# Differential attention: four PSUM banks for the scores, one pair of banks for the output products woven into it

## The edit

Scores of the differential attention go to banks 4, 5, 0 and 1 in turn, and a score matmul waits for the piece two pairs back instead of one. Products 26 to 29 all use banks 2 and 3, each starting after the product before it has been added to `xt`; one attention step is put ahead of the start of each of products 27 to 29. Product 30 goes back to banks 0 and 1 and first waits for all score pieces to have been read.

```diff
--- before.py
+++ after.py
@@ -458,6 +458,10 @@
             return st[:, 10, (n % 2) * HALF:(n % 2 + 1) * HALF]
 
         K_HI_NA = (11, 16)
+
+        def dif_bank(p):
+
+            return (4, 5, 0, 1)[p % 4]
 
         def key_parts(kind, c):
 
@@ -703,7 +707,7 @@
         @block.tensor
         def _(pe):
             def product(stack, l, n, hi, lo, chunks=KC, k0=0, before_chunk=None, between=(), after_output=False,
-                        read=None, reads=()):
+                        read=None, reads=(), free=None, bank=None):
 
 
 
@@ -716,7 +720,7 @@
 
                 pe.wait_ge(w_split.handle, w_split.at(stack, l, w_index + 1))
 
-                pe.wait_ge(taken.handle, taken.at(stack, l, n - 1))
+                pe.wait_ge(taken.handle, taken.at(stack, l, n - 1 if free is None else free))
                 i, at = 0, [(2 * b + 1) * 3 * chunks // max(1, len(between)) // 2 for b in range(len(between))]
                 for k in range(chunks):
                     if before_chunk:
@@ -728,7 +732,7 @@
                                     work()
                             i += 1
                             for h in range(2):
-                                last = pe.matmul(ps[:, 2 * j + h, :], w[:, w_slot, (w_k + k) * P:(w_k + k + 1) * P],
+                                last = pe.matmul(ps[:, (2 * j if bank is None else bank) + h, :], w[:, w_slot, (w_k + k) * P:(w_k + k + 1) * P],
                                                  part[:, k0 + k, h * HALF:(h + 1) * HALF],
                                                  start=(k == 0 and w is w_hi and part is hi),
                                                  stop=(k == chunks - 1 and w is w_lo))
@@ -790,10 +794,10 @@
                             cols = slice(piece[0] * P, (piece[-1] + 1) * P)
                             for j in range(2):
                                 p, rows = state["p"], slice(HD * j, HD * (j + 1))
-                                if p >= 2:
-
-                                    pe.wait_ge(biased.handle, biased.at(stack, l, p0 + p - 1))
-                                pe.matmul(ps[:, 4 + j, 0:len(piece) * P], st[rows, 4 + t, n * P:(n + 1) * P],
+                                if p >= 4:
+
+                                    pe.wait_ge(biased.handle, biased.at(stack, l, p0 + p - 3))
+                                pe.matmul(ps[:, dif_bank(p), 0:len(piece) * P], st[rows, 4 + t, n * P:(n + 1) * P],
                                           st[rows, 18 + t, cols], start=True, stop=True).then_inc(scored.handle, 1)
                                 state["p"] += 1
                         return
@@ -1086,8 +1090,13 @@
                 pe.wait_ge(r_out.handle, r_out.at(1, l, NB))
                 steps = attention(1, l, "dif", 0, 0, 0,
                                   lambda t, kt: st[:, 10 + kt // 2, (kt % 2) * HALF + t * P:(kt % 2) * HALF + (t + 1) * P], P)
-                for n in range(26, 31):
-                    product(1, l, n, in_hi, in_lo, chunks=4, between=share("dif", steps, n - 26))
+                for n in range(26, 30):
+                    first, *rest = share("dif", steps, n - 26)
+                    if n > 26:
+                        first()
+                    product(1, l, n, in_hi, in_lo, chunks=4, between=rest if n > 26 else [first] + rest, free=n, bank=2)
+                pe.wait_ge(biased.handle, biased.at(1, l, ad["pieces"]))
+                product(1, l, 30, in_hi, in_lo, chunks=4, between=share("dif", steps, 4))
                 product(1, l, 31, in_hi, in_lo, chunks=4)
 
                 product(1, l, 32, in_hi, in_lo, chunks=4, k0=4, before_chunk=chunk_wait(1, l, 4))
@@ -1605,11 +1614,11 @@
                 dve.tensor_tensor(to, ps[:, 2 * j:2 * j + 2, :].rearrange("p a b -> p (a b)"), rfac[:, :], ALU.mult
                                   ).then_inc(taken.handle, 1)
 
-            def add_to_x(stack, l, n, c):
+            def add_to_x(stack, l, n, c, bank=None):
 
                 dve.wait_ge(done.handle, done.at(stack, l, n + 1))
                 last = dve.tensor_tensor(xt[:, c, :], xt[:, c, :],
-                                         flat(ps, 2 * (n % 2), 2), ALU.add)
+                                         flat(ps, 2 * (n % 2) if bank is None else bank, 2), ALU.add)
                 last.then_inc(taken.handle, 1)
 
             def split_lo(stack, l, base, source, scale=None, chunks=range(KC)):
@@ -1750,7 +1759,7 @@
 
                             dve.sem_inc(dve_step)
                             a, w = (piece[0] - tiles[0]) * P, len(piece) * P
-                            dve.tensor_tensor_reduce(exp_buffer(kind, m)[:, a:a + w], ps[:, 4 + j, 0:w],
+                            dve.tensor_tensor_reduce(exp_buffer(kind, m)[:, a:a + w], ps[:, dif_bank(state["p"]) if kind == "dif" else 4 + j, 0:w],
                                                      bias(n, t if kind == "dif" else t + j)[:, a:a + w], -SCALE, first,
                                                      ALU.add, ALU.min, negm[:, n % 2, i:i + 1]).then_inc(biased.handle, 1)
                             state["p"] += 1
@@ -2190,7 +2199,7 @@
                 for c in range(2, KC - 1):
                     for work in share("dif", steps, c - 2):
                         work()
-                    add_to_x(1, l, 24 + c, c)
+                    add_to_x(1, l, 24 + c, c, bank=2 if c < 6 else None)
                 dve.wait_ge(mixed_out.handle, mixed_out.at(1, l, NB))
                 split_lo(1, l, 0, lambda c: st[:, c, :], chunks=range(4, 8))
                 add_to_x(1, l, 31, 7)
```

## The computation

```python
def diff_attention(q, k, v, lam):          # q,k: (B,S,H,2,d)  v: (B,S,H,2d); S=1024, H=4, d=64
    for i in range(S // Q_BLOCK):          # Q_BLOCK = 128: eight rounds
        qb, kb, vb = q[:, q0:kend], k[:, :kend], v[:, :kend]      # causal: kend = q0 + 128
        s = jnp.einsum('bqhjd,bkhjd->bhjqk', qb, kb).astype(jnp.float32) * scale
        s = s - slopes[None, :, None, None, None] * dist
        s = jnp.where(dist >= 0, s, -jnp.inf)
        p = jax.nn.softmax(s, axis=-1)
        a = p[:, :, 0] - lam * p[:, :, 1]
        outs.append(jnp.einsum('bhqk,bkhe->bqhe', a.astype(vb.dtype), vb))
...
        ret = jax.nn.silu(rg) * ret                   # retention, width 512
        dif = (rmsnorm_2(dif, diff_norm[l]) * (1.0 - lam_init)).reshape(B, S, DIFF_V_W)
        mix = jnp.concatenate([ret, dif], axis=-1)
        h = h + mix @ w_out[l]                        # (1024 x 1024) @ (1024 x 1024)
```

## Where the time went without the edit

| what | value |
|---|---|
| time, median of 3 runs | 3519.69 us (3516.09 to 3520.6) |
| the profiled execution's own time | 3522.63 us |
| its span | 3520.8 us |
| TensorE matmul busy | 3419.0 us (97%) |
| TensorE weight load busy | 2763.0 us (78%) |
| VectorE busy | 1953.6 us (55%) |
| ScalarE busy | 993.0 us (28%) |
| GpSimd busy | 1479.4 us (42%) |
| granted TensorE clock, mean | 0.989 |

### Profiler output for the unedited kernel

The page is one execution under the profiler, slowest core; times in us unless marked ns, Lnnn a source line. Parts: engine busy times, 40 slices in busy tenths (PEclk is TensorE's granted clock), DMA queues, the critical chain, the costliest instruction groups (busy, mean ns, idle before and its releaser), DMA issues.

```text
span 3520.8 us, 42509 instructions
## 1 busy us (share of the span) xinstructions
PE 3419.0 (97%) x16504; PEld 2763.0 (78%) x16504; DVE 1953.6 (55%) x2935; ACT 993.0 (28%) x1863; POOL 1479.4 (42%) x960
## 2 busy tenths in 40 slices
PE   8999999999999999999999999999999999999997
PEld 7887788887788888567888888888875778888885
DVE  5668545668546233778555642331447675555315
ACT  2220342130343001555333320110026543333102
POOL 4425324425314433106555535544330275554443
PEclk9999999999999999999999999999999999999998
DMA  4112103102101111103222252111110122223322
GB/s 151 43 48 59 57 19 90 42 31 77 63 13 42 48 48 38 41 7 108 90 84 78 84 197 84 55 53 48 37 60 7 43 107 90 84 78 132 142 74 77
DMA packets 72812, 240.24 MB, mean 68 GB/s; under 512 B 21952, under 2 KB 22336, under 8 KB 66240
## 3 DMA queue, kind: packets, MB, share of 16 engines
q1 hardware_dynamic: 50112, 205.54, 17.4%
q10 hardware_dynamic: 22528, 32.31, 2.9%
HBM read 196.94 MB, written 41.68 MB: 68 GB/s over the span
## 4 chain that ended last, share of the span: by engine, by line
PE 84%; DVE 12%; ACT 2%; issue 2%; DMA 0%; ACTq 0%; DVEq 0%
PE ps L731 48%; PE ps L1127 23%; PE ps L863 4%; DVE st L1911 2%; PE ps L846 2%; PE ps L796 2%; PE ps L817 2%; DVE st L1629 1%; DVE space_hi L1753 1%; DVE xt L1611 1%; DVE in_lo L1623 1%; PE ps L753 1%; PE ps L880 1%; DVE in_lo L1620 0%; ACT st L1232 0%
## 5 line engine op out<-in xcount | busy, mean ns | idle before, releaser
L612 POOL TENSOR_TENSOR w_hi<-w_raw,ones_r 128x512 fp32r<-128x512 f32 x364 | 457.6, 1257 | 1620.1 <-PE ps L731 1588.7
L1127 PE MATMUL ps<-sl_r,sl_r 128*128 128x512 f32 x3696 | 846.2, 391 | 6.6 <-DVE sl_r L2224 6.5
L1127 PEld LDWEIGHTS ps<-sl_r,sl_r 128*128 128x128 f32 x3696 | 697.2, 189 | 154.1 <-DVE sl_r L2224 8.2
L731 PE MATMUL ps<-in_hi,w_hi 128*128 128x512 f32 x2176 | 698.8, 403 | 30.7 <-DVE st L1605 10.8
L731 PE MATMUL ps<-in_hi,w_lo 128*128 128x512 f32 x2176 | 681.4, 394 | 0.0
L731 PE MATMUL ps<-in_lo,w_hi 128*128 128x512 f32 x2176 | 678.9, 393 | 0.0
L615 POOL TENSOR_TENSOR w_lo<-w_raw,w_hi 128x512 fp32r<-128x512 f32 x364 | 528.4, 1452 | 28.5
L731 PEld LDWEIGHTS ps<-in_hi,w_hi 128*128 128x128 f32 x2176 | 395.7, 190 | 138.4 <-issue 54.2
L731 PEld LDWEIGHTS ps<-in_lo,w_hi 128*128 128x128 f32 x2176 | 409.0, 189 | 90.7 <-issue 4.4
L731 PEld LDWEIGHTS ps<-in_hi,w_lo 128*128 128x128 f32 x2176 | 406.7, 189 | 92.0 <-issue 6.0
L731 PE MATMUL ps<-sl_r,w_hi 128*128 128x512 f32 x1408 | 376.6, 389 | 0.2
(11 more groups left out here) (207 smaller groups left out, 3432.4 us busy)
## 6 DMA issues: line engine op xcount, KB each, us to landing
w_raw<-w_in SPq DMA_DIRECT2D x184, 512.0 KB, 3.5
raw_pair<-w_ffn SPq DMA_DIRECT2D x44, 1024.0 KB, 4.9
hid_kept<-sl SPq DMA_DIRECT2D x44, 512.0 KB, 2.6
sl<-hid_kept SPq DMA_DIRECT2D x44, 512.0 KB, 8.7
x_put_away<-xt SPq DMA_DIRECT2D x16, 512.0 KB, 7.7
xt<-x_put_away SPq DMA_DIRECT2D x16, 512.0 KB, 5.9
xt<-x_in ACTq DMA_DIRECT2D x8, 512.0 KB, 7.9
space_lo<-c_alibi ACTq DMA_DIRECT2D x2, 2048.0 KB, 7.9
```

Of the source, the lines that this page charges most:

```text
L612: pool.tensor_tensor(w_hi[:, j, cols], w_raw[:, j, cols], ones[:, 0:1].broadcast_to([P, HALF]), ALU.mult).then_inc(pool_own, 1)
L731: last = pe.matmul(ps[:, 2 * j + h, :], w[:, w_slot, (w_k + k) * P:(w_k + k + 1) * P], part[:, k0 + k, h * HALF:(h + 1) * HALF], start=(k ...
L1127: last = pe.matmul(ps[:, to[name], :], ring(sl_r, p, wp[w])[:, k * P:(k + 1) * P], half_of(sl_r, xp[x], k), start=(name in ("P1", "P5") an ...
```

## Timing with the edit

Run time stayed within half a per cent, down by 0.42%.

Beside 5 runs of the kernel before on the same chip (median 3520.56 us), the changed kernel took 3504.23 us (5 runs, 3501.38 to 3508.88): ratio 0.9958, 95% interval 0.9943 to 0.9973, that is 16.3 us less. The profiled execution is the longest of the five: 3508.88 us, span 3507.0 us, which is 13.8 us less than the span of before.

A forecast was written before the change was run, and what follows sets the result against it. TensorE was taken as the longer engine, partly waiting for VectorE. Gain 11.4 us less handovers 3 us gave 8.4 us a layer, 17 us for both: 3519.7 - 17 = 3503 us, range 3491 to 3518.

The forecast's parts named there:

- the longer engine: Attention stage, per layer: TensorE recorded busy 146.3 us, VectorE 118.2 us; some of TensorE's busy time is waiting.
- three quarters of the 15.2 us: Score matmuls: four banks let scores run one more pair ahead, giving back 11.4 us a layer of TensorE's waits.
- The handovers of the one pair of banks: Products 27 to 29: each starts after the one before is added to x, costing 1 us each, 3 us a layer.
- the attention step ahead of each start: Ahead of products 27 to 29: one attention step covers most of the wait for the product before.
- The 3530 us that it named for the other side: Late VectorE: handovers cost 4 us each, 24 us over six; score waits give back only 14 us; slower has chance 0.11.
- 17 us of forecast: Whole kernel: net gain of 8.4 us a layer, 17 us for both layers.
- The wait ahead of product 30: Product 30 waits for all biased scores: free, since an earlier transpose already waits for a later mix.
- The gap of 4.42 us: TensorE's transposes still wait for VectorE's mix, as in this 4.42 us gap; no bank helps there.

The follow-up runs named there:

- without the early handovers: Changed kernel, but up to unit 14 scores keep banks 4 and 5 and the old wait, product 26 in banks 0 and 1: 3500.20 us, ratio 0.9947.

## Looking back

### Why the prediction was right, and which of its steps missed

**The main cause.** The program is 16.3 us (0.42%) faster because a score matmul may start while the score pair ahead of it is still unread. The waits of TensorE's weight loads at the scores for VectorE's bias step fell from 11.8 to 3.2 us a layer, and the stretch in which most of them lie, from the second query block's heads to the seventh's, shrank from 103.5 to 93.8 us. With the old wait on the new banks the kernel took 3521.67 us beside 3518.93 us before, and the waits were back at 11.2 us; with half the added depth it took 3509.32 us. Only the depth of the wait was changed in both, so this is shown. Why a score must wait for a read at all is the bank: the Trainium skill, page "PSUM — Partial Sum Buffer", section "PSUM bank collisions raise a hardware error", says that accesses of two engines to one bank are to be kept apart by semaphores per bank, not per address. No run here tried it without.

**What bounds the stage.** The prediction took TensorE as the longer engine, with part of its busy time in truth waiting. That held: in the stretch named, VectorE's work stayed at 77 us while TensorE's busy time fell from 97.0 to 90.2 us, with no work taken from it. A score pair of 512 columns recorded as 1.74 us now takes 1.13 us.

**The gain: the share was right, the sum of the waits too large.** The prediction added the waits of the matmuls at the scores, 3.4 us, to those of their weight loads, 11.8 us, and counted three quarters of the 15.2 us, 11.4 us a layer, as coming back. The sum was wrong: each of the 8 waits of the matmuls ends with a wait of their weight loads and lies within it, so 11.8 us were waited. Of these 8.6 us went, 8.0 us of them in the stretch named (from 10.2 to 2.2 us), which became 9.7 us shorter. About 1.2 us of that are clock: in the kernel before half clock reached 3 us into that stretch, in the changed kernel it didn't, and with the old wait on the new banks the round behind the second heads took 19.3 us in the layer with such half clock and 18.0 us in the one without. The other 8.5 us are about all of what no longer waits. Three quarters of the 11.8 us would have been 8.9 us, close to that. The double count made the term 2.6 us a layer larger, and it missed the measured 9.7 us by only 1.7 us since the clock, which it hadn't counted, made up a part. That part is luck.

**The handovers of the one pair of banks.** Products 26 to 29 share banks 2 and 3, and each waits until VectorE has added the one before to x. The prediction counted 1 us each for products 27 to 29, 3 us a layer. This was too much for those three. At full clock, in layer one of a second profile of the changed kernel, the second heads come 48.35 us after the stage's begin instead of 48.19 us, and in the stretch behind them TensorE doesn't idle ahead of product 29. That the attention step ahead of each start hides the handovers was right and weighs more than was said: without it the kernel gained 3.0 us instead of 16.3 (3515.91 us beside 3518.93 before), and 5.3 us of idle a layer came out. The 3530 us that it named for the other side, with handovers of 4 us each, lay in that direction, but not so far.

**What was left out.** The prediction didn't see that product 26, too, has a handover: it shares its banks with product 25 and waits until that is added, 1.48 us idle that the kernel before hadn't. At full clock the stretch up to the first heads is 0.3 us longer for it (29.06 us beside 28.75 with product 26 in banks 0 and 1). But some executions then run at half clock for a while, which costs 1.5 to 3 us a layer. So two misses of opposite sign, the gain too large and the cost too large, met an unseen cost. That 17 us of forecast stood beside 16.3 us measured is in part luck.

**The wait ahead of product 30** for all score pieces was taken as free. No row of the waits shows TensorE held there by the bias step: right.

**The gap of 4.42 us** that no bank would help was rightly left out of the sum: it is 4.78 us now.

### What to carry to other kernels

Where two engines hand a buffer back and forth and each shows waits for the other, try one more pair of buffers, and count each wait of the longer engine once: a matmul's idle time and its weight load's, for the same read, are one wait. Here 8.6 of 11.8 us a layer went, and about as much came back as time. A lead of one bias step was not enough: half the added depth took away 3.9 us. Pay for the buffers where a handover can be hidden, and put ready work ahead of each handover: here that work was worth 13.3 us, most of the gain. Look also for the first handover of the new scheme, at the seam with the code ahead of it; it is easily missed.

### What the runs showed of the hardware

**Half clock after a short idle.** In the changed kernel's first profile the granted clock is 0.50 from 1425 to 1431 us. Ahead of that TensorE was busy for 8.0 us, then idle for 1.48 us, and busy again for 2 us. Of the ten stretches up to the first heads in the five profiles with that idle, five have a mean clock of 0.89 to 0.94 and five have 1.00; the four stretches without it (before, and without the early handovers) all have 1.00. That this idle brings the half clock is not shown further. The long idle of 4.4 to 4.8 us (7.0 us without the attention step ahead of each start) has half clock in every profile, which begins within it or at most 0.5 us behind it: layer two's second stretch, which holds it, has a mean clock of 0.91 before and 0.83 in the changed kernel. The Trainium skill, page "TensorE: Matmul & The Clock Gate", part "The HAM clock gate", says that throttled is the default state and activity releases it; the traces agree, 0.50 being the lower of the two levels, 1.2 of 2.4 GHz.

**Small VectorE operations that take seven times their time.** In the long gap of TensorE, ahead of product 28, VectorE works on tiles of 128 x 4. From the changed kernel's timeline of VectorE:

```profile
2645.80 0.67 DVE L1680 TENSOR_TENSOR small<-small 128x4 f32<-128x4 f32 x1
2646.51 0.16 DVE L1681 SCALAR_TENSOR_TENSOR small<-small 128x4 f32<-128x4 f32 x1
2646.70 1.12 DVE L1682 SCALAR_TENSOR_TENSOR small<-small 128x4 f32<-128x4 f32 x1
2647.86 0.96 DVE L1680 TENSOR_TENSOR small<-small 128x4 f32<-128x4 f32 x1
```

And from its timeline of GpSimd:

```profile
2645.41 1.04 POOL L616 TENSOR_TENSOR w_hi<-w_raw,ones_r 128x512 fp32r<-128x512 f32 x1 [31.64 <-PE ps L735]
2646.53 1.27 POOL L619 TENSOR_TENSOR w_lo<-w_raw,w_hi 128x512 fp32r<-128x512 f32 x1
2647.76 1.04 POOL L616 TENSOR_TENSOR w_hi<-w_raw,ones_r 128x512 fp32r<-128x512 f32 x1
```

An operation that takes 0.16 us where GpSimd rests (the median of the 96 on L1680, and of the 96 on L1682) takes up to 1.12 us and ends with GpSimd's instruction: 2646.70 + 1.12 = 2647.82 against 2646.53 + 1.27 = 2647.80 us, and 2647.86 + 0.96 = 2648.82 against 2647.76 + 1.04 = 2648.80 us. The one of 0.16 us slipped in between two of them. The Trainium skill, page "SBUF — State Buffer", section "SBUF: two separate sides", describes it: a VectorE operation with two SBUF inputs and a GpSimd operation that reads SBUF lock a shared pair of ports for a whole instruction, and the later one waits. The trace agrees. So the weight split on GpSimd, released by the end of a product, probably lengthens the gap in which TensorE waits for VectorE; what it would be without was not tried.
